# The second mixer's core of a four-mixer block: state per 128 tokens, level products over second-half queries, and more early output products

**Profile.** How to read it: one execution, slowest core, us unless ns; L and a number is a source line. 1 busy time by engine, 2 the same in 40 slices (tenths; PEclk the granted TensorE clock), 3 DMA queues, 4 the chain that set the end, 5 groups by cost and what they waited for, 6 DMA issues and landing times.

```text
span 2500.0 us, 30400 instructions
## 1 busy us (share of the span) xinstructions
PE 2430.7 (97%) x11368; PEld 1988.6 (80%) x11368; DVE 1344.4 (54%) x1882; ACT 999.5 (40%) x1490; POOL 64.0 (3%) x74
## 2 busy tenths in 40 slices
PE   8999999999999989999999989999999999999999
PEld 7787788888787867888887768788888787878887
DVE  5654554432538865544325675777533445677731
ACT  5454432222435544423224664444322433444421
POOL 0000000000003320000000000000000000000000
PEclk9999999999999999999999999999999999999999
DMA  4111222332231102232322203233323221232232
GB/s 153 52 58 60 84 92 94 101 116 87 76 102 51 52 17 93 93 101 90 120 92 78 76 26 118 68 101 101 110 92 98 76 68 58 86 101 92 99 116 80
DMA packets 68451, 214.18 MB, mean 86 GB/s; under 512 B 6512, under 2 KB 17520, under 8 KB 68352
## 3 DMA queue, kind: packets, MB, share of 16 engines
q1 hardware_dynamic: 67600, 210.85, 25.9%
q0 software_dynamic: 752, 1.97, 0.3%
HBM read 210.70 MB, written 2.10 MB: 85 GB/s over the span
## 4 chain that ended last, share of the span: by engine, by line
PE 59%; DVE 2%; ACT 2%; issue 0%; ACTq 0%; DVEq 0%
PE bank L258 16%; PE bank L260 16%; PE bank L259 16%; PE bank L328 4%; PE bank L320 3%; PE bank L2038 1%; PE bank L2071 1%; ACT w_hi L227 0%; PE bank L891 0%; PE bank L1620 0%; DVE w_lo L232 0%; PE bank L882 0%; PE bank L1593 0%; DVE bank L719 0%; ACT up_conv_g L677 0%
## 5 line engine op out<-in xcount | busy, mean ns | idle before, releaser
L258 PE MATMUL bank<-x_hi,w_hi 128*128 128x512 f32 x1792 | 712.2, 397 | 12.0 <-DVE w_lo L232 7.3
L260 PE MATMUL bank<-x_hi,w_lo 128*128 128x512 f32 x1792 | 700.9, 391 | 0.0
L259 PE MATMUL bank<-x_lo,w_hi 128*128 128x512 f32 x1792 | 700.7, 391 | 0.0
L232 DVE TENSOR_TENSOR w_lo<-raw,w_hi 128x1024 fp32r<-128x1024 f32 (+1 forms) x368 | 471.2, 1290 | 259.9 <-ACT w_hi L227 259.2
L227 ACT ACTIVATE w_hi<-raw 128x1024 fp32r<-128x1024 f32 (+1 forms) x368 | 403.6, 1107 | 115.0 <-PE bank L260 68.9
L258 PEld LDWEIGHTS bank<-x_hi,w_hi 128*128 128x128 f32 x1792 | 338.5, 189 | 89.5 <-issue 14.3
L259 PEld LDWEIGHTS bank<-x_lo,w_hi 128*128 128x128 f32 x1792 | 338.4, 189 | 72.4 <-issue 3.6
L260 PEld LDWEIGHTS bank<-x_hi,w_lo 128*128 128x128 f32 x1792 | 338.3, 189 | 71.7
L258 PE MATMUL bank<-up_a_hi,w_hi 128*128 128x512 f32 x704 | 273.9, 389 | 0.0
L259 PE MATMUL bank<-up_a_lo,w_hi 128*128 128x512 f32 x704 | 273.9, 389 | 0.0
L260 PE MATMUL bank<-up_a_hi,w_lo 128*128 128x512 f32 x704 | 273.9, 389 | 0.0
(11 more groups left out here) (353 smaller groups left out, 2815.6 us busy)
## 6 DMA issues: line engine op xcount, KB each, us to landing
raw<-in_w_up SPq DMA_DIRECT2D x176, 512.0 KB, 3.3
raw<-in_w_down SPq DMA_DIRECT2D x64, 704.0 KB, 4.2
raw<-in_w_fox_qk SPq DMA_DIRECT2D x16, 512.0 KB, 3.3
raw<-in_w_hgrn_qf SPq DMA_DIRECT2D x16, 512.0 KB, 3.4
raw<-in_w_fox_v SPq DMA_DIRECT2D x8, 512.0 KB, 4.7
raw<-in_w_fox_out SPq DMA_DIRECT2D x8, 512.0 KB, 3.2
raw<-in_w_hgrn_v SPq DMA_DIRECT2D x8, 512.0 KB, 3.4
raw<-in_w_hgrn_g SPq DMA_DIRECT2D x8, 512.0 KB, 3.4
```

The lines of the kernel that those rows point to most:

```text
L232: nc.vector.tensor_tensor(w_lo[:, slot, 0:size], raw[:, slot % 2, 0:size], w_hi[:, slot, 0:size].bitcast(F32), ALU.subtract).then_inc(sem( ...
L258: nc.tensor.matmul(out, w[0], x[0], start=first, stop=False)
L259: nc.tensor.matmul(out, w[0], x[1], start=False, stop=False)
L260: return nc.tensor.matmul(out, w[1], x[0], start=False, stop=last)
```

**Starting point.**

| what | value |
| --- | --- |
| time, median of 3 runs | 2498.01 us (2496.3 to 2503.26) |
| profiled execution, its own time | 2501.84 us |
| span of the profile | 2500.0 us |
| TensorE busy | 2430.7 us (97%) |
| VectorE busy | 1344.4 us (54%) |
| ScalarE busy | 999.5 us (40%) |
| GpSimd busy | 64.0 us (3%) |

**Task.**

```python
def hgrn2_recurrence(h, w_in, lb, g_norm_w, w_out):
    proj = jnp.einsum('bsd,de->bse', h, w_in)
    q, f_logit, i_val, g = jnp.split(proj, [D_MODEL, 2 * D_MODEL, 3 * D_MODEL], axis=-1)
    f = lb + (1.0 - lb) * jax.nn.sigmoid(f_logit.astype(jnp.float32))
    log_f = jnp.log(f)
    k = 1.0 - f
...
    bc = jnp.cumsum(to_chunks(log_f), axis=3)
...
    def step(state, xs):
        q_t, k_t, v_t, b_t = xs
        o_inter = jnp.einsum('bhtk,bhkv->bhtv', q_t * jnp.exp(b_t), state)
        diff = b_t[:, :, :, None, :] - b_t[:, :, None, :, :]
        decay = jnp.exp(jnp.where(causal[:, :, None], diff, -jnp.inf))
        scores = jnp.einsum('bhtk,bhsk,bhtsk->bhts', q_t, k_t, decay)
        o = o_inter + jnp.einsum('bhts,bhsv->bhtv', scores, v_t)
        b_last = b_t[:, :, -1, :]
        k_dec = k_t * jnp.exp(b_last[:, :, None, :] - b_t)
        new_state = jnp.exp(b_last)[..., None] * state + jnp.einsum('bhsk,bhsv->bhkv', k_dec, v_t)
        return new_state, o
...
    o = rmsnorm(o, g_norm_w) * jax.nn.silu(g)
    return jnp.einsum('bsd,de->bse', o.reshape(bsz, seq, D_MODEL).astype(h.dtype), w_out)
```

**Patch.** The state is carried every 128 tokens: three products and three updates per head instead of seven, and the score levels become four (halves of 64, 32, 16 and 8) and the near one. Each level's product moves only the 64 second-half queries of a 128-token tile, so two levels share one bank. All the differences are made by GpSimd, written into the level tiles, where ScalarE and VectorE then work in place. Queries, keys and decays have two buffers. The copy of the values on GpSimd is gone. The gate projection is cut in two by the state products. In the drain, products of four output tiles in four banks are put between the parts. The diff, cut to its core (empty lines and most removed lines left out):

```diff
+        def out_early(pe, name, c, ks, ready, banks=2):
             done = early.setdefault((name, c), [])
+            out_products(pe, name, c, u_of(name) + c, ks, ready, not done, False, c % banks)
             done += ks
...
+                    i = 4 * j + c
+                    if banks == 4:
+                        if i >= 4:
+                            pe.wait_ge(sem("y_ready"), DT * s + i - 3)
+                    elif (s, j, c) > (0, 0, 1):
+                        bank_free(pe, s, i)
...
+        LEVELS = 4
...
+            return t.rearrange("p (g x y) -> p g x y", x=2, y=64 >> l)
...
+                wait(pe, "hg_pr", 6 * m + l + 1)
+                if l % 2 == 0:
+                    wait(pe, "hg_acc", 5 * (m - 1) + l + 2)
+                for tt in range(TT):
+                    t = lv[l][:, tt * P:(tt + 1) * P]
+                    at = 256 * (l % 2) + 64 * tt
+                    out = ps[2 + l // 2][:, at:at + 64].rearrange("p (g y) -> p g y", y=64 >> l)
+                    ins = nc.tensor.matmul(out, t, halves(t, l)[:, :, 1, :], start=True, stop=True)
+                ins.then_inc(sem("hg_lv"), 1)
+            def near(m):
+                wait(pe, "hg_pr", 6 * m + 6)
+                wait(pe, "hg_acc", 5 * m)
                 for tt in range(TT):
                     sl = slice(tt * P, (tt + 1) * P)
+                    ins = nc.tensor.matmul(ps[6][:, sl], near_k[:, sl], near_q[:, sl], start=True, stop=True)
                 ins.then_inc(sem("hg_lv"), 1)
...
+            def state(b):
+                wait(pe, "hg_kdh", b + 1)
+                wait(pe, "hg_st", 3 * b)
+                for tt in range(TT - 1):
+                    ins = nc.tensor.matmul(ps[5][:, tt * P:(tt + 1) * P], kd[:, tt, :], hv[:, b, tt, :], start=True, stop=True)
+                ins.then_inc(sem("hg_ds"), 1)
+            def output(b):
+                wait(pe, "hg_acc", 5 * b + 5)
+                wait(pe, "hg_qe", b + 1)
+                wait(pe, "hg_st", 3 * b + 3)
+                wait(pe, "hg_on", b)
+                sc, qe = scs[b % 2], qes[b % 2]
+                for tt in range(TT):
+                    sl = slice(tt * P, (tt + 1) * P)
+                    ins = nc.tensor.matmul(ps[7][:, sl], hv[:, b, tt, :], sc[:, sl], start=True, stop=not tt)
+                    if tt:
+                        ins = nc.tensor.matmul(ps[7][:, sl], st[:, tt - 1, :], qe[:, sl], start=False, stop=True)
+                ins.then_inc(sem("hg_o"), 1)
+            def norm(o):
+                wait(pe, "hg_sq", o + 1)
+                wait(pe, "hg_kdh", o + 1)
+                nc.tensor.matmul(ps[4][:], ones[:], ho, start=True, stop=True).then_inc(sem("hg_ms"), 1)
...
+            for p in range(HEADS):
                 m, b, o = p - 1, p - 2, p - 3
+                slot = 2 * (p % 2)
+                if o >= 0:
+                    norm(o)
+                wait(pe, "hg_q", p)
+                pe_unit(pe, 2, slot, u0 + 2 * p, 0)
+                if b >= 0:
+                    near(b)
+                    turn(b, b)
+                wait(pe, "hg_fl", p)
+                pe.wait_ge(sem("split_ready"), u0 + 2 * p + 2)
+                pe_unit_k(slot + 1, 1, range(0, 4))
+                if b >= 0:
+                    state(b)
+                pe_unit_k(slot + 1, 1, range(4, DT))
+                if m >= 0:
                     level(m, 0)
                     level(m, 1)
+                if b >= 0:
+                    output(b)
+                if m >= 0:
                     level(m, 2)
                     level(m, 3)
+            norm(5)
+            near(6)
+            wait(pe, "hg_q", HEADS)
+            part(0, [0, 1])
+            turn(6, 6)
+            part(0, [2, 3, 4])
+            state(6)
+            level(7, 0)
+            level(7, 1)
+            wait(pe, "hg_fl", HEADS)
+            part(1, [0, 1, 2, 3, 4])
+            level(7, 2)
+            level(7, 3)
+            output(6)
+            near(7)
+            part(0, [5])
+            norm(6)
+            part(1, [5])
+            turn(7, 7)
+            wait(pe, "hg_acc", 5 * 7 + 2)
+            part(2, [0, 1])
+            state(7)
+            part(2, [2, 3, 4])
+            output(7)
+            wait(pe, "hg_acc", 5 * 7 + 4)
+            part(3, [0, 1])
+            norm(7)
+            part(2, [5])
+            part(3, [2, 3, 4, 5])
+            for c in range(4):
+                part(c, [6])
+            pe_out(pe, 2, "hgrn_out", out_ready, 4)
...
+                level(2)
+                if proj:
+                    used(act, u0 + 2 * p)
+                    wait(act, "hg_qe", p - 1)
+                    cp(hq[p % 2][:], ps[0][:], "hg_q")
+                level(3)
+                if out:
+                    wait(act, "hg_kdt", b + 1)
+                    wait(act, "hg_ds", b)
+                    cp(kd[:], tiles(ps[4][:]), "hg_kdh")
+                if lev:
+                    wait(act, "hg_d", 6 * m + 5)
+                    ex(near_k[:], near_q[:], "hg_e", -1.0)
+                    wait(act, "hg_e", 7 * m + 5)
+                    ex(near_q[:], near_q[:], "hg_e")
+                if proj:
+                    ahead(convert_act, act, "hgrn_qf", 2 * (p % 2) + 1, u0 + 2 * p + 1, p >= HEADS - 2)
+                elif p == HEADS:
+                    ahead(convert_act, act, "hgrn_out", 1, u_out + 1, False)
+                if lev:
+                    wait(act, "hg_d", 6 * m + 6)
+                    ex(kd_flat[:], kd_flat[:], "hg_e")
...
+            def take(head, l):
+                sc = scs[head % 2][:]
+                wait(dve, "hg_acc", 5 * head + l)
+                if l == 4:
+                    nc.vector.copy_predicated(tiles(sc), lv_mask[:, 3:4, :].to_broadcast([P, TT, P]),
+                                              tiles(ps[6][:])).then_inc(sem("hg_acc"), 1)
+                    return
+                bank = ps[2 + l // 2][:, 256 * (l % 2):256 * (l % 2) + 256]
+                if l == 0:
+                    nc.vector.tensor_copy(halves(sc, 0)[0:64, :, 1, :],
+                                          bank[0:64, :].rearrange("p (g y) -> p g y", y=64)).then_inc(sem("hg_acc"), 1)
+                    return
+                y_ = 64 >> l
+                out = sc.rearrange("p (t g x y) -> p t g x y", t=TT, x=2, y=y_)[:, :, :, 1, :]
+                mask = lv_mask[:, l - 1:l, :].rearrange("p o (g x y) -> p o g x y", x=2, y=y_)[:, :, :, 1, :]
+                nc.vector.copy_predicated(out, mask.to_broadcast([P, TT, 64 // y_, y_]),
+                                          bank.rearrange("p (t g y) -> p t g y", t=TT, y=y_)).then_inc(sem("hg_acc"), 1)
+            for p in range(HEADS + 3):
                 m, b, o = p - 1, p - 2, p - 3
+                proj, lev, out, norm = p < HEADS, 0 <= m < HEADS, 0 <= b < HEADS, 0 <= o < HEADS
                 def product(l):
+                    if lev:
+                        wait(dve, "hg_e", 7 * m + l + 1)
+                        t = halves(lv[l][:], l)
+                        nc.vector.tensor_tensor(t[:, :, 1, :], halves(hq[m % 2][:], l)[:, :, 1, :], t[:, :, 1, :], ALU.mult)
+                        tt_(t[:, :, 0, :], halves(hk[m % 2][:], l)[:, :, 0, :], t[:, :, 0, :], ALU.mult, "hg_pr")
+                if out:
+                    wait(dve, "hg_lv", 5 * b + 4)
+                    take(b, 2)
                     take(b, 3)
...
+                product(0)
...
+                product(1)
...
+                product(2)
+                if out:
+                    wait(dve, "hg_lv", 5 * b + 5)
+                    take(b, 4)
+                product(3)
+                if lev:
+                    wait(dve, "hg_e", 7 * m + 6)
+                    tt_(near_k[:], hk[m % 2][:], near_k[:], ALU.mult, "hg_pr")
+                    tt_(near_q[:], hq[m % 2][:], near_q[:], ALU.mult, "hg_pr")
+                if out:
                     wait(dve, "hg_ds", b + 1)
                     wait(dve, "hg_dec", b + 1)
                     wait(dve, "hg_o", b)
+                    nc.vector.tensor_copy(st[:, 0, :], ps[5][:, 0:P]).then_inc(sem("hg_st"), 1)
+                    for c in (1, 2):
+                        wait(dve, "hg_st", 3 * b + c)
+                        nc.vector.scalar_tensor_tensor(st[:, c, :], st[:, c - 1, :], decs[b % 2][:, c:c + 1],
+                                                       ps[5][:, c * P:(c + 1) * P], ALU.mult, ALU.add).then_inc(sem("hg_st"), 1)
+                if lev:
+                    wait(dve, "hg_e", 7 * m + 7)
+                    tt_(kd_flat[:], hk[m % 2][:], kd_flat[:], ALU.mult, "hg_kd")
+                    wait(dve, "hg_eb", m + 1)
+                    tt_(qes[m % 2][:], hq[m % 2][:], qes[m % 2][:], ALU.mult, "hg_qe")
...
+                if proj:
+                    used(dve, u0 + 2 * p + 1)
+                    wait(dve, "hg_b", p)
+                    nc.vector.tensor_scalar(sg0, ps[1][:], -80.0, None, ALU.max).then_inc(sem("hg_fl"), 1)
+                if lev:
```

(200 more changed lines are left out.)

176 lines of the change are left out of this document (16 added, 160 removed).

**Predicted.** The prediction took TensorE to bound the mixer, with VectorE close behind. From 2498 us it took 9 us for the steps and start and 12 us for the drain, giving 2477 us, range 2463 to 2491 us.

**Outcome.** The edit hardly moved the run time (-0.35%).

The kernel after takes 2491.72 us (median of 6 runs, 2490.89 to 2492.61) beside 2500.8 us for the kernel before (6 runs, 2496.3 to 2504.24). The ratio is 0.9965, with a 95% interval from 0.9952 to 0.9978. The profiled run took 2491.66 us with a span of 2489.9 us, against 2500.0 us.

What follows compares the result with a forecast made beforehand.

Steps and rivals of the forecast that it cites:

- 9 us gained in the steps and the start: Mixer stage ahead of the drain: 1.2 us saved a step, 9 us over seven steps and the start.
- 12 us in the drain: Drain: 15 more k-steps begun early fill waits and keep the clock up, taking 12 of 12.4 us idle and some 6 clock-lost.
- TensorE's work per step: Steady step: eight state and eight output products fewer (1.0 and 1.1 us), a fourth level costing 1.1 us; net about 1.0 us.
- The step: Steady step of 22.00 us: to save 1.2 us, with little of TensorE's 1.24 us of idle time coming back.
- GpSimd's longer series: Between gate scan and keys: GpSimd's part grows from 7.30 to about 9.5 us; the chain takes 20 to 22 us a step.
- the way to a slower kernel: GpSimd's series and contention with VectorE stretch the gate cycle to about 24 us, the drain waits too: 2508 us; slower 0.07.

**Why the forecast had the direction and not the size.**

The forecast was 2477 us (2463 to 2491 us): 9 us gained in the steps and the start, and 12 us in the drain. Measured: 2491.72 us, 9 us faster. Cut at TensorE's first level product of head 0, of head 1 and of head 6 and at the end of the output projection, the stage has a start (one head), a loop of five steps and a drain; in the profiles it went from 216.5 to 204.8 us. **The main cause of the gain is the drain**, 8.9 us shorter, 8.1 us of it by the early products of the two further output tiles: with these left out the drain took 84.9 us instead of 76.8. The loop gave 6.4 us and the start took 3.5 us back, so that the two gave 2.9 us (130.9 to 128.0) where 9 were forecast.

- **TensorE's work per step.** The forecast counted 1.0 us less: fewer state and output products, a further level, and records of 64 columns as dear as those of 128. The last nearly holds (0.125 against 0.135 us). The saving was 1.56 us (20.76 to 19.20 us busy), so it was sized too small.
- **The step.** It was to fall by 1.2 us and fell by 1.3 us on the mean of the loop's five (21.7 to 20.4 us; VectorE's cycle behind them went from 21.9 to 21.0 us). That the size came out is in part luck, as the reason did not. The forecast took GpSimd's longer series, one instruction after another, as the brake, and its busy time came as forecast (9.35 us, for about 9.5). With that series kept at 9.4 us but made of fills that read nothing (and GpSimd's differences cut to next to nothing, so that the decay between tokens is left out), the cycle fell to 19.5 us. Most of the brake is that VectorE and GpSimd hold each other up, which the forecast named only as the way to a slower kernel. VectorE's groups in one step, after (the engine's view by lines: busy us, mean ns), and then with the fills:

```profile
L1496 DVE TENSOR_TENSOR hgrn_lv<-hgrn_q_b,hgrn_lv 128x256 f32<-128x256 f32 x4 | 3.3, 830 | 0.0
L231 DVE TENSOR_TENSOR w_lo<-raw,w_hi 128x1024 fp32r<-128x1024 f32 x2 | 2.9, 1432 | 0.0
L1466 DVE TENSOR_TENSOR hgrn_lv<-hgrn_k_b,hgrn_lv 128x256 f32<-128x256 f32 x4 | 2.5, 633 | 0.0
...
L1466 DVE TENSOR_TENSOR mix_lo<-hgrn_ho,mix_hi 128x512 fp32r<-128x512 f32 x1 | 1.5, 1525 | 0.0
L1466 DVE TENSOR_TENSOR hgrn_ho<-hgrn_ho,hgrn_g 128x512 f32<-128x512 f32 x1 | 1.1, 1096 | 0.0
```

```profile
L231 DVE TENSOR_TENSOR w_lo<-raw,w_hi 128x1024 fp32r<-128x1024 f32 x2 | 2.4, 1218 | 0.0
L1467 DVE TENSOR_TENSOR hgrn_lv<-hgrn_k_b,hgrn_lv 128x256 f32<-128x256 f32 x4 | 1.8, 457 | 0.0
L1497 DVE TENSOR_TENSOR hgrn_lv<-hgrn_q_b,hgrn_lv 128x256 f32<-128x256 f32 x4 | 1.7, 426 | 0.9 <-ACT hgrn_lv L1365 0.8
...
L1467 DVE TENSOR_TENSOR hgrn_ho<-hgrn_ho,hgrn_g 128x512 f32<-128x512 f32 x1 | 0.7, 724 | 0.0
...
L1467 DVE TENSOR_TENSOR mix_lo<-hgrn_ho,mix_hi 128x512 fp32r<-128x512 f32 x1 | 0.7, 694 | 0.0
```

  These five groups take 4 x 0.404 + 2 x 0.214 + 4 x 0.176 + 0.831 + 0.372 = 3.95 us more beside GpSimd's differences. All have two inputs in SBUF. GpSimd waits likewise: one of its halves takes 1.61 us where others take 0.61. The Trainium skill has a rule for this on the page "SBUF — State Buffer", section "Who interferes with whom": a VectorE instruction with two SBUF inputs contends with a GpSimd instruction that reads SBUF, not with one that only writes it. The trace agrees on both halves: the same product takes 0.830 us on the mean beside the differences, 0.426 us beside the fills and 0.41 us in the kernel after while GpSimd is idle.
- **What held TensorE in the step.** VectorE is then so late with the gate that ScalarE, in its order, makes the square for the normalisation behind the gate's functions, and in three of the loop's five steps TensorE waits 1.6 to 1.8 us for it; the other two take 19.00 us. With GpSimd's work all but gone the steady step is 19.0 us without a wait, and the loop 96.2 us in place of 102.2; with the fills it is 96.8 us.
- **The start.** The forecast's 9 us covered the start without a term of its own. It became 3.5 us longer: TensorE waited 2.88 us for the copy of head 0's keys, which ScalarE made behind an exponential that waited for GpSimd, and the projections ahead of that wait ran in part at the slow clock (24 products in 7.9 us, against 6.0 us in a later step). But the wait alone does not explain what is missing: with the copy moved ahead in ScalarE's order the start took 21.1 us and the loop 106.6, together 127.7 us in place of 128.0, since TensorE then waited for VectorE, whose cycle stayed at 20.5 to 21.0 us. With GpSimd's work all but gone the two took 114.4 us, and with the fills 123.2.
- **The drain.** The early products took away the waits of the last head, such as the 4.34 us for its last low part, but 12 us became 8.9. In the two drain stretches TensorE was still idle 5.04 and 3.84 us (6.20 and 6.23 before). The copy of the keys stands behind such an exponential here too, and TensorE waited 3.26 us for it (1.39 us with GpSimd's work all but gone); a second wait of 1.21 us came from the copy's place behind that of a head's output, which waited 1.54 us for VectorE, and stayed at 1.22 us without GpSimd's work. Behind the first wait its clock fell: 16 level records took 3.51 us in place of 1.89. With the copy moved ahead in ScalarE's order the drain took 69.6 us and the kernel 2484.56 us, 6 to 7 us less. TensorE waited 2.54 us more for the split weights of the fifth output tile: ScalarE begins them only behind its copies of the first two tiles, and the first four now end within 2 us of each other.

The step that failed is thus the price of GpSimd's longer series and of its hold-up with VectorE. The sum had it only as idle time of a step that does not come back; it had no term for it at the start, which gave back 3.5 of the loop's 6.4 us, nor in the drain, where no projections cover a wait on that series. In place of 9 us the start and the loop gave 2.9 us, and in place of 12 us the drain gave 8.9. With GpSimd's work all but gone the start took 18.2 us in place of 25.8, and the drain 70.0 in place of 76.8.

What stays open: why the granted clock behind the stage was higher in two of the four runs with little GpSimd work, worth 7 us, and whether the gain of the moved copy and an unhindered VectorE add up; they were not tried together. The fills are not the differences without their reads in every respect, so that the split of the lost 2 us a cycle into 1.5 us of hold-up and 0.5 us of length is an estimate.

**What to carry to other kernels.**

Work moved to GpSimd is not free for VectorE: price VectorE's two-input instructions that run beside GpSimd's reads with the lengthened durations, not with those they have alone. Read a software pipeline's start and drain as stages of their own, since a copy that stands late in an engine's order can cost nothing in the steady loop and a wait of 3 us where nothing covers it. But add the start to the loop before a gain there is counted: here 4.7 us gained at the start were 4.4 us lost in the loop, whose limit was another engine. When a change in such a pipeline moves the total little, cut the stage at fixed instructions and compare start, loop and drain, and read the step from several cycles, as single ones here took 19.00 to 22.36 us.

**What the runs showed of the hardware.**

After an idle 3.26 us TensorE ran its next records at the lower of its two clock levels, 1.2 GHz (granted clock 0.50; 0.63 us a record, 0.43 us apart, against 0.39 and 0.23), for 9.6 us in the kernel after and for 6.8 us in the one with early products of two tiles only; a wait of 1.2 us in the same drain was followed by records of 0.39 us. Of the waits for the normalisation one of 1.56 us was followed by slow projections (granted clock 0.50 at first, 24 products in 7.1 us), and those of 1.60 and 1.81 us by fast ones (1.00, 6.0 and 6.1 us), in the same program.
